# Two chained transformer blocks on eight cores: late weight buffers opened elsewhere, retention arrays repacked, the last product's halves apart

## The diff under test

Four things are edited.

1. **Slots.** Slots 15 and 16 move to `v1 + 4K` and `v1 + 12K`, where `sbv`, the split softplus and `z_tmp` of the attention lie, and are opened by its last product (`o_done`) with tiles 66 and 67. A slot 17 at `var + 2K`, over `sbq`, is opened by the last scores (`z_done`) with tile 62. Slots 8 and 10 now open with tiles 74 and 75, 7 and 9 with 79 and 80, 11 to 14 with 83 to 86. From tile 87 on a load takes the slot of the tile 18 numbers before it.
2. **Arrays.** `x_own` goes to the place of `mg`; the product of `psb` and its gate is written over `gates` in place of `mg`. `t_own` goes over `rs`; two matmuls after the second norm that read `rs` read `rg`. `rk`, `hk`, `mix`, `ret`, `f_own`, `f_silu` and `merged_own` move within the retention's region.
3. **A wait.** ScalarE's copies of the turned h (`hk`) get one more wait: the first two for the last rotated `rk` (`rk_done`), the others for the last retention scores (`s_done`).
4. **The last product.** The order of `ffo` is (0,0), (1,0), (0,1), (0,2), (1,1), (1,2), and the weight stream with it. A new item `final_first` ahead of the last drain sums the squares of the first half; `final` sums those of the second.

```diff
-    items += [("ffo", u, i) for i in range(3) for u in range(2)] + [("drain",), ("final",)]
+    items += [("ffo", u, i) for u, i in ((0, 0), (1, 0), (0, 1), (0, 2), (1, 1), (1, 2))] + [("final_first",), ("drain",), ("final",)]
...
-RAW_SLOTS = 17
+RAW_SLOTS = 18
...
-SLOT_OPENS = {after_tile(("rk", 2)) + 8: (8, 10), after_tile(("rk", 3)) + 10: (7, 9), after_tile(("psb", 1)) + 12: (15, 11, 12, 13, 14),
-              after_tile(("psb", 1)) + 17: (16,)}
+SLOT_OPENS = {after_tile(("rg", 2)) + 8: (17,), after_tile(("rq", 0)) + 9: (15, 16), after_tile(("rk", 2)) + 11: (8, 10),
+              after_tile(("rk", 3)) + 13: (7, 9), after_tile(("psb", 1)) + 15: (11, 12, 13, 14)}
...
-        mg = blocks(place("mg", top + 4 * (N_OWN_CONST + TB * OWN + 8), KB * OWN, F32), OWN)
+        x_own = blocks(place("x_own", top + 4 * (N_OWN_CONST + TB * OWN + 8), KB * OWN, F32), OWN)
...
-        t_own = blocks(place("t_own", var + 2 * K, KB * OWN, F32), OWN)
+        t_own = blocks(place("t_own", 96 * K, KB * OWN, F32), OWN)
...
-        rk = [blocks(place(f"rk_{i}", v1 + 4 * K * i, 2 * T, F32), T) for i in range(2)]
-        hk_at = (v1 + 8 * K, v1 + 12 * K, v1 + 16 * K, v + 16 * K)
+        rk = [blocks(place(f"rk_{i}", v + 16 * K + 4 * K * i, 2 * T, F32), T) for i in range(2)]
+        hk_at = (v + 8 * K, v + 12 * K, v + 16 * K, v1)
...
-                                          48 * K, 56 * K, 64 * K, 72 * K, v, v1 + 8 * K), 2)]
+                                          48 * K, 56 * K, 64 * K, 72 * K, v1 + 4 * K, v1 + 12 * K, var + 2 * K), 2)]
...
-        slot_opens |= {15: (s_decayed, RET_HEADS), 16: (mix_done, KB // 2)}
+        slot_opens |= {15: (o_done, GROUPS), 16: (o_done, GROUPS), 17: (z_done, GROUPS)}
...
-            def own_norm(i):
+            def own_norm(i, ks=range(KB)):
...
-                for k in range(KB):
+                for k in ks:
...
+                if ks[-1] < KB - 1:
+                    return
                 last.then_inc(xo_stat, 1)
                 if i == 0:
                     for _ in range(2):
-                        nc.tensor.matmul(at_ps[:, 0, :], mean_m[:, :], rs[:, :], start=True, stop=True, skip_group_check=True)
+                        nc.tensor.matmul(at_ps[:, 0, :], mean_m[:, :], rg[:, 0:8, :].rearrange("p b t -> p (b t)"), start=True, stop=True, skip_group_check=True)
...
+                    elif kind == "final_first":
+                        own_norm(1, range(KB // 2))
+                    elif kind == "final":
+                        own_norm(1, range(KB // 2, KB))
...
                         act.wait_ge(hk_turned, 2 * q + 1)
+
+                        act.wait_ge(*((rk_done, 2 * RET_HEADS) if q < 2 else (s_done, RET_HEADS)))
...
-                    nc.vector.tensor_tensor(mg[:, bs, :], turned, gates[:, bs, :], ALU.mult).then_inc(y_taken, 1)
+                    nc.vector.tensor_tensor(gates[:, bs, :], turned, gates[:, bs, :], ALU.mult).then_inc(y_taken, 1)
```

More of the change, by code:

```diff
@@ L77 @@
 STEPS = ("own_h", "late", "late_sum", "late_turn", "pick_h", "split", "scores", "after", "attend", "gain2", "rope", "gates", "ret_scores", "turn_h", "mix_h", "drain", "head_squares",
-         "head_norm", "norm2", "final")
+         "head_norm", "norm2", "final_first", "final")
 def plan():
@@ L342, in build_program @@
         gp2 = place("gp2", top + 4 * (N_OWN_CONST + TB * OWN), 8, F32)
-        mg = blocks(place("mg", top + 4 * (N_OWN_CONST + TB * OWN + 8), KB * OWN, F32), OWN)
+        x_own = blocks(place("x_own", top + 4 * (N_OWN_CONST + TB * OWN + 8), KB * OWN, F32), OWN)
         rope_own = own_const[:, O_ROPE:O_ROPE + 2 * OWN].rearrange("p (s t) -> p s t", s=2)
         h_own = blocks(place("h_own", var, KB * OWN, F32), OWN)
-        t_own = blocks(place("t_own", var + 2 * K, KB * OWN, F32), OWN)
+        t_own = blocks(place("t_own", 96 * K, KB * OWN, F32), OWN)
         sbq = blocks(place("sbq", var + 4 * K, KB * P, F32), P)
-        x_own = blocks(place("x_own", var + 8 * K, KB * OWN, F32), OWN)
         y_copy = place("y_copy", var + 10 * K, 2 * TILE_W, F32)[:, :].rearrange("p (s c) -> p s c", s=2)
@@ L375, in build_program @@
         rt = blocks(place("rt", v + 8 * K, 2048, F32), T)
-        rk = [blocks(place(f"rk_{i}", v1 + 4 * K * i, 2 * T, F32), T) for i in range(2)]
-        hk_at = (v1 + 8 * K, v1 + 12 * K, v1 + 16 * K, v + 16 * K)
+        rk = [blocks(place(f"rk_{i}", v + 16 * K + 4 * K * i, 2 * T, F32), T) for i in range(2)]
+        hk_at = (v + 8 * K, v + 12 * K, v + 16 * K, v1)
         hk = [place(f"hk_{i}", o, TB * TILE_W, F32)[:, :].rearrange("p (j d) -> p j d", j=TB) for i, o in enumerate(hk_at)]
-        mix = place("mix", v + 8 * K, KB * RET_HEADS * OWN, F32)[:, :].rearrange("p (k h t) -> p k h t", k=KB, h=RET_HEADS)
+        mix = place("mix", v, KB * RET_HEADS * OWN, F32)[:, :].rearrange("p (k h t) -> p k h t", k=KB, h=RET_HEADS)
         o_raw = blocks(place("o_raw", v1, 2 * KB * OWN, F32), OWN)
[L383 to L386, removed]
+        ret = blocks(place("ret", v + 16 * K, 2 * KB * OWN, F32), OWN)
+        f_own = blocks(place("f_own", v + 8 * K, FFB * OWN, F32), OWN)
+        f_silu = blocks(place("f_silu", v + 13 * K + 512, 2 * OWN, F32), OWN)
+        merged_own = blocks(place("merged_own", v + 14 * K, KB * OWN, F32), OWN)
         raw_at = [w_raw_flat[:, 0:2048], w_raw_flat[:, 2048:4096]]
@@ L1295, in _ @@
                         head_norm(item[1])
-                    elif kind in ("norm2", "final"):
-                        own_norm(("norm2", "final").index(kind))
+                    elif kind == "norm2":
+                        own_norm(0)
+                    elif kind == "final_first":
+                        own_norm(1, range(KB // 2))
+                    elif kind == "final":
+                        own_norm(1, range(KB // 2, KB))
                     elif kind == "drain":
@@ L2206, in take @@
                     dve.wait_ge(y_taken, u + 1)
-                    nc.vector.tensor_tensor(merged_own[:, bs, :], y_sum[:, u % 2], mg[:, bs, :], ALU.add).then_inc(merged, 1)
+                    nc.vector.tensor_tensor(merged_own[:, bs, :], y_sum[:, u % 2], gates[:, bs, :], ALU.add).then_inc(merged, 1)
                 elif kind == "out":
```

## What the kernel has to compute

```
hmix = modulate(rmsnorm(x, g_norm1), shift1, scale1)
sb_q, sb_k, sb_v, r_q, r_k, r_v, r_g, br = split(hmix @ w_in)
o_sb  = stick_breaking_attention(sb_q, sb_k, sb_v)        # 16 heads of 64
o_ret = silu(r_g) * head_rmsnorm(retention(rotary(r_q), rotary(r_k) * 256**-0.5, r_v))   # 4 heads
g_sb, g_ret = split(sigmoid(br + b_branch))
merged = g_sb * (o_sb @ w_proj_sb) + g_ret * (o_ret @ w_proj_ret)
x = x + gate1 * (merged @ w_out)
a, u = split(modulate(rmsnorm(x, g_norm2), shift2, scale2) @ w_ffn_in)
x = x + gate2 * ((silu(a) * u) @ w_ffn_out)               # 2816 wide
out = rmsnorm(x, g_final)
```

## Baseline

| | us |
|---|---|
| median of the 3 runs | 816.34 |
| the 3 runs | 813.38, 816.34, 922.82 |
| the profiled execution | 815.26 |
| its span on the slowest core (7) | 813.5 |
| spans of cores 0 to 7 | 810.0, 808.1, 809.3, 807.0, 809.2, 805.8, 811.5, 813.5 |
| TensorE, VectorE, ScalarE, GpSimd busy on core 7 | 773.3, 442.5, 242.4, 73.1 |

### Its profile

How to read it: one execution, slowest core, us unless ns; L and a number is a source line. 1 busy time by engine, 2 the same in 40 slices (tenths; PEclk the granted TensorE clock), 3 DMA queues, 4 the chain that set the end, 5 groups by cost and what they waited for, 6 DMA issues and landing times.

```text
span 813.5 us, 11682 instructions; the slowest of 8 cores (805.8 to 813.5 us)
## 1 busy us (share of the span) xinstructions
PE 773.3 (95%) x4968; PEld 583.5 (72%) x4968; DVE 442.5 (54%) x614; ACT 242.4 (30%) x332; POOL 73.1 (9%) x135
## 2 busy tenths in 40 slices
PE   2999999999999999999999899999999999989975
PEld 1576465665778888787899688888887787666643
DVE  2448595958786789866679454637245230220001
ACT  2425122132662542324235131313231013121101
POOL 4004042240001000110010011101000000000000
PEclk9999999999999999999999999999999999999999
DMA  8978886835127334684582998797755899999994
GB/s 268 318 252 249 273 223 222 246 105 196 52 95 243 128 121 139 211 261 150 168 272 83 317 313 290 263 309 248 253 199 196 297 315 327 326 339 340 339 334 149
DMA packets 36387, 191.82 MB, mean 236 GB/s; under 512 B 4720, under 2 KB 4976, under 8 KB 21104
## 3 DMA queue, kind: packets, MB, share of 16 engines
q1 hardware_dynamic: 24768, 151.82, 56.1%
q0 software_dynamic: 11136, 37.95, 15.5%
q10 hardware_dynamic: 432, 1.31, 0.4%
HBM read 182.21 MB, written 0.26 MB: 224 GB/s over the span
## 4 chain that ended last, share of the span: by engine, by line
PE 80%; DMA 7%; DVE 6%; ACT 4%; issue 2%; POOL 1%; SPq 0%; DVEq 0%; ACTq 0%
PE ps L1050 15%; PE ps L692 13%; PE ps L649 9%; PE ps L651 8%; PE ps L650 8%; PE ps L701 7%; DMA w_raw<-w_stream 4%; PE at_ps L931 3%; DMA spread<-ypad 2%; PE at_ps L789 2%; PE at_ps L1210 2%; ACT w_hi L1307 1%; PE at_ps L756 1%; PE at_ps L1142 1%; PE at_ps L1017 1%
## 5 line engine op out<-in xcount | busy, mean ns | idle before, releaser
L649 PE MATMUL ps<-h_hi,w_hi 128*128 128x512 f32 (+1 forms) x304 | 114.1, 375 | 2.7 <-DVE h_lo L1839 1.6
L651 PE MATMUL ps<-h_hi,w_lo 128*128 128x512 f32 (+1 forms) x304 | 110.1, 362 | 0.0
L650 PE MATMUL ps<-h_lo,w_hi 128*128 128x512 f32 (+1 forms) x304 | 109.9, 362 | 0.0
L692 PE MATMUL ps<-h_hi,w_hi 128*128 128x512 f32 x240 | 95.9, 399 | 0.0
L692 PE MATMUL ps<-h_lo,w_hi 128*128 128x512 f32 x240 | 93.7, 390 | 0.0
L1050 PE MATMUL ps<-w_raw,h_own 128*64 128x256 f32 x736 | 84.1, 382 | 1.1 <-DVE h_own L2112 0.8
L1918 DVE SCALAR_TENSOR_TENSOR y_sb<-ypad,cols,y_sb 128x512 f32<-128x512 f32 x112 | 75.3, 749 | 0.4 <-ACT y_sb L1453 0.4
L1707 DVE TENSOR_TENSOR w_lo<-w_raw,w_hi 128x2048 fp32r<-128x2048 f32 x28 | 64.1, 2290 | 19.8 <-ACT w_hi L1307 19.8
L1050 PEld LDWEIGHTS ps<-w_raw,h_own 128*64 128x64 f32 x736 | 51.9, 137 | 27.9 <-issue 3.1
L649 PEld LDWEIGHTS ps<-h_hi,w_hi 128*128 128x128 f32 x304 | 57.4, 189 | 16.1 <-issue 5.4
L1783 DVE SCALAR_TENSOR_TENSOR mod_acc<-mod_chunk,c_silu,mod_acc 128x1024 f32<-128x1024 f32 x42 | 53.9, 1282 | 26.0 <-DMA mod_chunk<-mod_stream 24.5
(11 more groups left out here) (272 smaller groups left out, 1214.0 us busy)
## 6 DMA issues: line engine op xcount, KB each, us to landing
w_raw<-w_stream SPq DMA_DIRECT2D x119, 1024.0 KB, 11.1
mod_chunk<-mod_stream POOLq DMA_DIRECT2D x56, 512.0 KB, 7.2
spread<-ypad POOLq DMA_DIRECT2D x64, 131.0 KB, 6.9
mod_chunk<-mod_stream SPq DMA_DIRECT2D x15, 512.0 KB, 8.3
early_chunk<-mod_stream SPq DMA_DIRECT2D x9, 512.0 KB, 8.9
y_sb<-mod_stream SPq DMA_DIRECT2D x8, 512.0 KB, 9.9
gs_sb<-mod_stream SPq DMA_DIRECT2D x8, 512.0 KB, 13.8
w_raw<-w_stream SPq DMA_DIRECT2D x6, 512.0 KB, 15.2
```

The costliest lines, as they stand in the source:

```text
L649: nc.tensor.matmul(out_ap, a_hi, b_hi, start=start, stop=False, skip_group_check=True)
L650: nc.tensor.matmul(out_ap, a_hi, b_lo, start=False, stop=False, skip_group_check=True)
L651: last = nc.tensor.matmul(out_ap, a_lo, b_hi, start=False, stop=stop, skip_group_check=True)
L692: nc.tensor.matmul(ps[:, bank, m, :], w_hi[:, slot, k, c], part[:, k, :], start=k == 0 and part is src_hi, stop=False, skip_group_check=True)
```

## Forecast, written ahead of the run

The prediction took the weight stream (DMA) as the bound. From the profiled 815.26 us, 4.8 for the slots and 0.6 for the last product gave 809.9, stated as 810 for the median; range 805.5 to 815.5 us.

## On the chip

The kernel needs nearly the same time, 0.44% less.

Over nine executions each, the changed kernel takes 810.69 us in the median (808.35 to 919.51) and the kernel before 814.01 (812.60 to 922.82). The ratio is 0.9956 with a 95% interval of 0.9935 to 0.9976: about 3.6 us less, between 2.0 and 5.3. The forecast was 810. (The one execution near 920 us on either side is disturbed and stays out of the ratio.) The profiled execution took 808.45 us, with a span of 806.7 on its slowest core, now core 0.

The account below looks back on a forecast made before the run.

Parts of the forecast that it names:

- The bound: Whole tail: the weight stream sets the end; TensorE is second, its waits for late tiles only 8.3 us in all.
- The slots: Weight ring from about 586 us: three tiles move into idle DMA time, 9.4 us of lead, of which 4.8 is kept.
- The lead kept: At tile 87, issued at 684.6 into an empty queue and landing 7.0 us later: 4.8 us gained, standing to the end.
- The last product: Kernel's end: table load and first half's work leave the path through the new order, net gain 0.6 us.
- 35 tiles' worth: Stream from tile 87 to the end, the length over which a lower memory rate was priced.
- Edits at nothing: In-place gates, moved arrays and ScalarE's added wait on turned h cost nothing; that wait has 2.7 us of margin.
- The sum: Whole kernel: 815.26 − 4.8 − 0.6 = 809.9 us for the profiled execution, given as 810 for the median.
- the slower rival: From tile 87 on the stream loses speed; from 319 GB/s on the kernel is slower than before; chance 0.05.
- The lead is burnt: Rival: idle time only moves, the queue runs empty from 685 us, little is gained: 812 to 815.3 us; chance 0.22.
- TensorE becomes the bound: Rival: the queue never empties after the turned h, all 8.3 us of waits go, 806.4 us; chance 0.11.
- The stream loses speed: Rival, tile 87 to the end: both cores draw together; 330 GB/s costs 2.1 us, 310 gives 818.8; chance 0.05.
- The clock: A fall of TensorE's granted clock on some core, before and after alike: 1 to 2 us either way, within the range.

Follow-up runs that it names:

- e6: Changed kernel without slot 17, so 17 slots: 825.46 us, ratio 0.9971; 806.0 us mean span on cores with full clock, against 806.3 before.
- e4: Changed kernel with a nineteenth slot, opened by the last retention scores: 824.43 us, ratio 1.0113 to before; 799.3 us mean span on cores with full clock.
- e2: Kernel before with only the new order of the last product and squares summed in halves: 818.28 us, ratio 1.0044; full-clock cores 806.9 against 806.5.
- e1: Changed kernel with the last product in its old order, squares summed in one go: 825.12 us, no ratio; full-clock cores 801.7 against 806.5 before.
- e9: The changed kernel with a nineteenth slot, run once more on another chip: 824.58 us (before 825.66); 799.5 us mean span on cores with full clock.
- e7: Changed kernel with half-size tile 118 padded by zeros to full size: 827.02 us, ratio 1.0001 to before; 802.3 us on cores with full clock.

## Review

### Why the prediction was right, and where it wasn't

**The bound: right.** The stream set the end before, and does after; TensorE's waits fell by 4.0 us of the 4.8 named. In the forecast these were to be about 3.5 us; they are 3.7 on core 0 and 3.8 in the mean.

**The slots: right in kind, a little small.** Tiles 66 and 67 are issued at 602.2 and 602.6 on core 0. Tile 87 is issued at 680.8, since core 0 is 3.8 us ahead of the core that the rows were from, and finds a queue with the last of one tile in it. (The prediction's own sum has that tile in at 685.1, half a microsecond behind the issue at 684.6, and still calls the queue empty.) It lands after 6.7 us here and after 4.7 to 7.3 over the cores, 5.7 in the mean, where 7.0 was taken. The lead kept was 6.4 us at tile 87 and 5.4 at tile 89, against 4.8. e6 and e4 bear out the reasoning by single slots: 3.9 and 2.8 us, on either side of the 3.12 of a tile.

The Trainium skill (HBM Reference, Specifications), cited in the prediction for a share of 358 GB/s, would have given a lead of 5.1 us, nearer to the 5.4 at tile 89. The rate itself was not the page's: 336 GB/s from 740 to 780 us on core 0 after, as on core 7 before, so the agreement comes from the landing time that was taken too long and not from the share.

**The last product: the step that failed.** Its own side was sized right: the table load is off the path, and the closing steps are 0.8 us shorter where 0.6 was said. What failed is that the order of the stream was taken as free. The working priced what TensorE, ScalarE and VectorE do in another order and gave the moved tiles no term; "35 tiles' worth" to the end was held to be the same in either order. The new order, with its half-size tile further ahead, costs 1.1 to 1.4 us over the last five loads, and the part as a whole gives nothing where 0.6 was said: +0.4 in e2, and the slots alone do as well as the whole change. The prediction asked whether a queue gets more, and not what a load of another size costs at its new place.

**Edits at nothing: right.** The added wait on ScalarE met work long done. Core 0 of after, VectorE's last `rk` and ScalarE's first copy of turned h, beside the earlier trace rows:

```profile
653.58 0.68 DVE L2158 TENSOR_TENSOR rk<-rt 128x512 f32<-128x512 f32 x1
...
657.01 0.60 ACT L1668 ACTIVATE hk<-ps 128x512 f32<-128x512 f32 x1 [2.43 <-PE ps L1187]
```

The margin is 2.7 us (657.01 less 654.26), and what ended ScalarE's idle time is TensorE's transposes, as before.

**The sum.** Forecast 5.4 us. Seen, by the cores with their full clock, 4.2 to 4.3: of the lead of 5.4 at tile 89 there are 3.5 left at tile 122, and the closing steps add 0.8. On the slowest core it is 3.6. That the median landed on the forecast owes something to the median before, which went from 816.34 with three executions to 814.01 with nine; the 810 was made from the higher one. From 814.01 the same 5.4 us would have given 808.6, and the change would have come out 2.1 us above it. Two slips of the prediction carry nothing: the first of its last eight slices has 297 GB/s and not 313, and in the slower rival the gain is gone from 320 GB/s on (35 × 0.16 us are 5.6, not 5.4).

**The rivals.** *The lead is burnt*: no, it stands at 5.2 us ninety microseconds on. *TensorE becomes the bound*: not with eighteen slots, where three waits are left; with nineteen nearly. Its condition, that the queue never empties, is not what brought it there: it was a tile more. *The stream loses speed*: not over the 35 tiles (336 GB/s), but in the last 4 MB, which is where the 1.6 us went. The order alone makes 1.1 of it (before against e2), which is another reason than the one given; the slots alone make 0.4 (before against e1), and there the reason given may hold. Core 4 of after shows it at the same place as e2:

```profile
784.67 1.08 PE L1048 MATMUL ps<-w_raw,f_own 128*64 128x256 f32 x8 [1.04 <-DMA w_raw<-w_stream]
...
787.85 5.36 PE L1048 MATMUL ps<-w_raw,f_own 128*64 128x256 f32 x32 [2.09 <-DMA w_raw<-w_stream]
...
793.63 2.81 PE L1048 MATMUL ps<-w_raw,f_own 128*64 128x256 f32 x24
```

and core 4 of before, with four even waits in its place:

```profile
787.68 1.95 PE L1050 MATMUL ps<-w_raw,f_own 128*64 128x256 f32 x16 [0.83 <-DMA w_raw<-w_stream]
790.78 1.95 PE L1050 MATMUL ps<-w_raw,f_own 128*64 128x256 f32 x16 [1.15 <-DMA w_raw<-w_stream]
793.66 2.87 PE L1050 MATMUL ps<-w_raw,f_own 128*64 128x256 f32 x24 [0.93 <-DMA w_raw<-w_stream]
797.87 2.81 PE L1050 MATMUL ps<-w_raw,f_own 128*64 128x256 f32 x24 [1.34 <-DMA w_raw<-w_stream]
```

*The clock*: its worth was put at 1 to 2 us, with no row behind that size. On the chip of the first comparison nothing speaks against it (67 of 72 cores at 0.99 or more). On the others it was much more, as the last section shows.

### What to carry to other kernels

Where a stream of weights sets the end, one buffer more in the ring, opened while the stream stands idle, was worth about one tile's transfer here, until the engine's waits were used up: count those waits first. Opening the same number of buffers earlier was worth next to nothing. A reordering changes the stream too, and tiles of another size should be priced at their new place; a half-size load moved ahead in a busy stream cost seven to nine tenths of a full one. And where an engine is within 1% of the stream, ask what its clock will be on a chip that grants less.

### What the runs showed of the hardware

**A granted clock of 0.81, by pairs of cores.** Spans and mean granted clocks of four cores of one execution of e9:

```profile
core 4: 801.4 us, clock 0.994
core 5: 797.4 us, clock 0.998
core 6: 821.7 us, clock 0.964
core 7: 818.8 us, clock 0.965
```

They are the four of one die. Stretches of core 6 and then of core 5 in that execution, columns as above:

```profile
660.00:670.00 10.00, 10.00 (x62) 9.21 (x62) 1.97 (x3) 1.79 (x3) 0.00 (x0) 0.99 0.85 280
670.00:730.00 60.00, 58.96 (x398) 39.55 (x399) 7.14 (x17) 11.72 (x25) 0.00 (x0) 0.81 0.97 323
740.00:780.00 40.00, 40.00 (x288) 22.91 (x286) 2.09 (x8) 5.68 (x17) 0.00 (x0) 0.81 0.99 331
```

```profile
670.00:730.00 60.00, 57.27 (x467) 39.78 (x467) 11.12 (x27) 14.58 (x31) 0.00 (x0) 1.00 0.99 332
740.00:780.00 40.00, 40.00 (x352) 24.81 (x350) 2.63 (x9) 4.79 (x16) 0.00 (x0) 1.00 1.01 329
```

The 0.81 lies between the clock's two levels of 1.2 and 2.4 GHz. Both cores are busy nearly throughout and get about the same rate from memory; core 6 does 288 matmuls in the time of 352. From 740 to 790 us, one matmul of the product with the weights took 439 ns on core 6 and 382 on core 5:

```profile
L1049 PE MATMUL ps<-w_raw,h_own 128*64 128x256 f32 x332 | 45.8, 439 | 0.0
```

```profile
L1049 PE MATMUL ps<-w_raw,h_own 128*64 128x256 f32 x224 | 25.7, 382 | 0.0
```

In all kernels that ran on these three chips, before included, cores came in two such groups, always in pairs: one with a mean clock of about 0.96, as core 6 with 0.81 from about 670 us, and one with about 0.98, as core 0 of this execution with 0.81 from about 734. The median span of the first group is 820.6 to 822.8 us over the other kernels and 820.9 to 822.9 in the kernel before, that of the second 809.0 to 810.9 and 809.8 to 811.2, and in the traces such a core waits 0.0 us for weights. TensorE is then its bound and no slot helps it. This is why e4, 7.2 us faster where the clock is full, has a ratio of 1.0113: in its executions more cores happened to be held (58% under 0.985, before 41%). Whether a TensorE with fewer waits is held more often, or chance made these shares, the runs don't tell.

The Trainium skill (TensorE: Matmul & The Clock Gate, Seeing it yourself) describes a peak-current limiter that takes the whole die to 13/16 of the clock once three of its cores run dense matmuls. The level is that of the rows (0.81). The reach isn't: in e9 cores 4 and 5 of the same die have 0.994 and 0.998 as means, and 1.00 in these stretches, beside core 6 with 0.81.

**A half-size load that costs well over half of a full one**, in a stream shared by both cores of a pair. A packet of 4096 bytes took 320 ns, one of 6144 372 and one of 8192 about 390, where the first and the last take 159 and 309 alone. Padding it by 0.5 MB made the last five loads 0.8 to 0.9 us longer and the span 0.2 (e7), where the bytes alone would make it 1.56.

**An issue that waits for the queue.** SyncE's issue of tile 120 took 8.7 us before (the longest in the earlier trace rows) and 6.6 us after. Twelve loads of the stream, this one with them, had not landed when it began, and ten when it ended.
